# Differential attention inside a fused encoder trunk: the short sequence's transposes in one PSUM bank, ScalarE's and VectorE's order at the turn of the head, and head 0's first scores between the halves of a product

## The chip, the cores and the metric

One NeuronCore of one Trainium2 chip runs the whole program. The metric is device time in microseconds (us). The kernel is written by hand in Bass: each engine (TensorE, VectorE, ScalarE, GpSimd, and SyncE for DMA) has an instruction list of its own, executed in the order written, and the lists meet only at semaphores.

## The reference, cut to what matters

```python
for i in range(DEPTH):                    # DEPTH = 2
    xn = rmsnorm(h, norm_mix[i])
    h = h + (mlstm_mixer if i % 2 == 0 else diff_attn)(xn, ...)
    h = h + swiglu(rmsnorm(h, norm_ffn[i]), ...)

# diff_attn: 8 heads, each with two components of width 64, values of width 128
q = partial_rope(_rms_f32(q, g_q)) * 64 ** -0.5 ;  k = partial_rope(_rms_f32(k, g_k))
p = softmax(q @ k.T)                      # per head and component
o = (p[:, 0] - lam * p[:, 1]) @ v         # per head
y = (_rms_f32(o, g_sub) * (1 - lambda_init)) ... @ w_out
```

Two sequences run through it, of 512 and of 256 tokens, each with 16 meta tokens in front, all in fp32. The change is in the second mixer, the differential attention.

## The kernel before, in words

The program runs in five stages: the mLSTM mixer, its FFN, the attention's projections and heads, its output projection, and the second FFN. Every matrix product splits its fp32 factors into a high and a low part and takes three passes of matmuls.

**Projections.** Queries, keys and values of the heads come from 84 numbered products (`MIX_ORDER`, m = 0 to 83), grouped in sevens, one seven for the keys and values of a head ("kv", i) and one for the queries of two heads ("q", i). A product is 12 matmuls of 128x128 by 400 columns, a half product is 6. `mix_product` does one or a half of one. GpSimd makes the low part of a product's weights (`mix_parts`) up to four products ahead; ScalarE (`mix_copy`) or VectorE (`mix_add`) takes each result out of PSUM, and the next product of the same bank waits for that.

**Heads.** The products are laid between the parts of the heads: those of head g = hd + 1 run inside head hd. `HALVES[hd]` says how many half products stand at each of 13 places (0 to 12) of TensorE's list of a head; `places_in` deals them out and `beside(place)` issues them. Products 0 to 16 run ahead of head 0; 14 to 16 (`N_FIRST` to `N_FIRST + N_AHEAD - 1`) are already of head 1.

A head works on six tiles of 128 queries. Tiles 0 to 3 are of the long sequence (528 keys), 4 and 5 of the short one (272 keys). A tile i passes through:

1. TensorE, `attn_scores(hd, odd, i)`: scores of both components into banks 0 to 2. The tiles share these banks, so it waits until `exps` of the tile before has read them (`probs_ready`).
2. VectorE, `maxima(i)`: a maximum and a scaled negative of it (`nb_ready`).
3. ScalarE, `exps(i)`: two exponentials, each with its sum (`probs_ready`).
4. VectorE, `combine(i)`: the difference of the two softmaxes (`a_ready`).
5. TensorE, `turn_attention(i)`: transposes of it, 128 keys at a time, into bank 4, and the 16 left over into columns 0 to 127 of bank 5 (`a_turned`). Columns 128 to 255 of bank 5 are `acc_o`, the output of the tile; so it first waits until VectorE has read the output of the tile before (`o_ready`).
6. ScalarE, `turned(i)`: two copies out of PSUM (`at_ready`).
7. TensorE, `attend(i)`: times the values, into `acc_o`. VectorE, `output(i)`: scaled out of PSUM (`o_ready`). ScalarE, `squared(i)`: sum of squares.

Beside that, TensorE turns the values of the head (`turn_values`, two parts, each followed by ScalarE's `values`), the roots for the keys of the next head (`turn_key_roots`, two parts, read by VectorE's `normalise_k`, whose end is `kn_ready`), and the finished output of the head before (`turn_output`, two parts, after ScalarE's `scale_output`, read by `deliver`). ScalarE takes square roots once in a head (`output_roots`, `key_query_roots`) between `exps(4)` and `exps(5)`.

The turn of the head is the end of TensorE's list of a head that is not the last:

```python
attend(hd, odd, 3)
beside(9)
turn_key_roots(hd + 1, 0); turn_attention(hd, 4); beside(11); turn_key_roots(hd + 1, 1)
attend(hd, odd, 4); attn_scores(hd + 1, even, 0); turn_output(hd - 1, even, 0); beside(12)
turn_output(hd - 1, even, 1); turn_attention(hd, 5)
# next head: attn_scores(hd + 1, .., 1); attend(hd, .., 5)
```

Of the kernel before, what the change touches and what calls it, by code (L numbers as in the profile page):

```python
# [28 lines left out]
P = 128  # L29
# [265 lines left out]
def sums_before(m):  # L295
# [11 lines left out]
EVEN, ODD = (2, 2, 1, 3, 2, 4, 2, 2, 1, 1, 0, 1, 1), (2, 2, 1, 3, 2, 3, 1, 2, 1, 1, 0, 1, 1)  # L307
HALVES = ((2, 1, 1, 2, 2, 4, 2, 2, 1, 1, 0, 1, 1), ODD, EVEN, ODD, EVEN, (2, 2, 1, 3, 2, 2, 1, 1, 0, 1, 0, 1, 0),
          (2, 2, 1, 3, 2, 1, 0, 1, 0, 1, 0, 1, 0))
# [114 lines left out]
def trunk(nc, x_prompt, x_sample, meta_tokens, norm_mix, norm_ffn, m_w_in, m_b_gate, m_g_head, m_w_out,  # L424
# [3 lines left out]
    with ctx:  # L428
# [755 lines left out]
        def _(pe):  # L1184
# [487 lines left out]
            def turn_attention(hd, i, first):  # L1672

                if not (first and i == 0):
                    pe.wait_ge(o_ready, hd * NQ + i)
                pe.wait_ge(a_ready, hd * NQ + (i + 1))
                for q, j in enumerate(OF_SEQ[Q_SEQ[i]]):
                    sz = TILES[j][2]
                    dst = ps[:, 4, q * P:(q + 1) * P] if sz == P else ps[0:sz, 5, 0:P]
                    mm = pe.transpose(dst, prob(i, 0)[:, q * P:q * P + sz], ident)  # L1680
                mm.then_inc(a_turned, 1)

            def attend(hd, odd, i):

                pe.wait_ge(at_ready, hd * NQ + (i + 1))
                if i == 0:
                    pe.wait_ge(va_ready, hd * 3 + 3)
                js = OF_SEQ[Q_SEQ[i]]
                for q, j in enumerate(js):
                    mm = pe.matmul(acc_o, at[:, i % 2, q, :], va[:, odd, j, :],  # L1690
                                   start=(q == 0), stop=(j == js[-1]), skip_group_check=True)
                mm.then_inc(o_done, 1)
# [87 lines left out]
            for m in range(N_OPENED, N_FIRST + N_AHEAD):  # L1780
                small = key_sums(0) if m == 9 else query_sums(0) if m == N_FIRST else ()
                for f in mix_product(MIX_ORDER[m], small=small):
                    f()
# [6 lines left out]
            attn_scores(0, 0, 0, first=True)  # L1790
# [47 lines left out]
        def _(ve):  # L1838
# [693 lines left out]
            def head(hd):  # L2532
# [64 lines left out]
                combine(hd, 4)  # L2597
                if short:
                    mix_add(("kv", g, 4))
                maxima(hd, odd, 5)  # L2600
                normalise_k(g, even, kx, 0)
                output(hd, odd, 3)
                if not odd and not short:
                    mix_add(("q", i + 1, 4))
                invert_query_roots(g, even)
                normalise_k(g, even, kx, 1)
                if short:
                    split_y(1)

                combine(hd, 5)  # L2610
                output(hd, odd, 4)
                maxima(g, even, 0)
# [81 lines left out]
            lambda_ready()  # L2694
            mix_add(("kv", 1, 3))
            maxima(0, 0, 0)
# [15 lines left out]
        def _(sc):  # L2712
# [518 lines left out]
            def turned(hd, i):  # L3231
# [3 lines left out]
                sc.activation(at[0:META, i % 2, full, :], ps[0:META, 5, 0:P], ACT.Copy).then_inc(at_ready, 1)  # L3235
# [19 lines left out]
            def head(hd, first=False, last=False):  # L3255
# [17 lines left out]
                elif short:  # L3273
                    mix_copy(("kv", g, 0))
                elif full:
                    mix_copy(("kv", g, 2))
# [55 lines left out]
                turned(hd, 3)  # L3332
                exps(hd, odd, 5)
                if odd and g + 1 < D_HEADS - 1:
                    mix_copy(("kv", g + 1, 0))

                squared(hd, odd, 3)
                if not first and not last:
                    scale_output(hd - 1, even)
# [3 lines left out]
                turned(hd, 4)  # L3343
                if last:
                    deliver(hd - 1, 0)
                squared(hd, odd, 4)
                if not first and not last:
                    deliver(hd - 1, 0)
                if not last:
                    exps(g, even, 0)  # L3350
                if not first:
# [21 lines left out]
            exps(0, 0, 0)  # L3373
            sc.wait_ge(attn_zeroed, 2)
# [38 lines left out]
```

## Time and profile before

| | |
|---|---|
| median of 3 runs | 1924.34 us (1920.27 to 1926.14) |
| the profiled execution | 1917.3 us |
| its span, first to last instruction | 1915.5 us |
| TensorE busy | 1851.5 us (97%) |
| GpSimd, VectorE, ScalarE busy | 1315.5, 1273.4, 937.7 us |
| mean granted TensorE clock | 0.989 of full |

The span is one execution of the profiler; the program's own time lies 1.8 us above it. An engine's share is a mean over all five stages, so what one place in the heads is worth is read from that place: which wait of TensorE's list ends there, and what ended it.

### The profile page before, as it was taken

The numbers are of one execution on the slowest core, as the hardware profiler recorded it, in microseconds if no ns is written. First come the engines' busy times: TensorE is split into PE (matmuls) and PEld (weight loads), VectorE is DVE, ScalarE is ACT, GpSimd is POOL, SyncE is SP. The second block draws the span as 40 slices with busy tenths as digits, with TensorE's granted clock in tenths as the row PEclk, the third lists the DMA queues.
The fourth block names the chain that finished last, engine by engine and source line by source line (L and its number), as shares of the span: only waits on it lengthen the run. The fifth ranks groups of instructions, "written<-read, shape, count | busy, mean of one in ns | idle before, by whom it ended". The sixth has DMA issues, their size and how long they took to land. (4 is left out here: it accounts for less than half of the span.)

```text
span 1915.5 us, 31447 instructions
## 1 busy us (share of the span) xinstructions
PE 1851.5 (97%) x10741; PEld 1743.8 (91%) x10741; DVE 1273.4 (66%) x2089; ACT 937.7 (49%) x2028; POOL 1315.5 (69%) x1729
## 2 busy tenths in 40 slices
PE   9999999999999999999889999988999999999999
PEld 8888888999999999998778787876889999999998
DVE  6757557778585756568765766665587675757573
ACT  6444344355444444446534555555465454544453
POOL 4453553677787777887587787772458787887885
PEclk9999999999999999999889999998999999999999
DMA  7889997458798977944355768664324435353534
GB/s 262 269 232 243 225 249 204 131 135 211 207 264 217 258 199 226 274 147 131 93 102 114 148 115 159 118 125 101 97 81 127 130 113 147 99 155 100 154 113 130
DMA packets 382827, 316.29 MB, mean 165 GB/s; under 512 B 15003, under 2 KB 323006, under 8 KB 382422
## 3 DMA queue, kind: packets, MB, share of 16 engines
q1 hardware_dynamic: 352128, 244.36, 42.3%
q0 software_dynamic: 28416, 69.21, 20.2%
q8 instruction: 82, 1.34, 0.3%
q10 hardware_dynamic: 2134, 0.82, 0.2%
q14 instruction: 67, 0.55, 0.1%
HBM read 305.44 MB, written 147.32 MB: 236 GB/s over the span
## 5 line engine op out<-in xcount | busy, mean ns | idle before, releaser
L1289 PE MATMUL ps<-sx,wh 128*128 128x400 f32 (+1 forms) x2044 | 530.4, 340 | 0.9 <-POOL wl L1127 0.5
L1127 POOL TENSOR_TENSOR wl<-raw,wh 128x256 fp32r<-128x256 f32 (+1 forms) x432 | 357.4, 858 | 96.3 <-ACT wh L2737 94.9
L1289 PEld LDWEIGHTS ps<-sx,wh 128*128 128x128 f32 x2044 | 373.1, 188 | 3.3 <-ACT gt L2752 1.1
L1289 PE MATMUL ps<-sx,wl 128*128 128x400 f32 (+1 forms) x1022 | 347.6, 340 | 0.0
L1127 POOL TENSOR_TENSOR wl<-raws,wh 128x256 fp32r<-128x256 f32 x328 | 281.7, 903 | 90.2 <-ACT wh L2737 89.7
L1054 POOL CAST wh<-raw 128x256 fp32r<-128x256 f32 x156 | 66.0, 464 | 257.9 <-PE ps L1204 183.4
L1289 PE MATMUL ps<-fx,wh 128*128 128x400 f32 (+1 forms) x904 | 235.5, 342 | 3.9 <-POOL wl L1127 3.5
L2114 DVE TENSOR_TENSOR h<-h,ps 128x400 f32<-128x400 f32 (+1 forms) x280 | 154.0, 559 | 126.6 <-PE ps L1289 126.6
L1537 PE MATMUL ps<-sx,wh 128*128 128x400 f32 x672 | 202.2, 376 | 12.3 <-issue 5.4
L2737 ACT ACTIVATE wh<-raw 128x512 fp32r<-128x512 f32 (+2 forms) x268 | 142.4, 535 | 101.7 <-PE ps L1289 86.9
L1289 PEld LDWEIGHTS ps<-sx,wl 128*128 128x128 f32 x1022 | 191.9, 188 | 0.0
L2737 ACT ACTIVATE wh<-raws 128x512 fp32r<-128x512 f32 (+2 forms) x202 | 108.3, 537 | 156.0 <-PE ps L1289 148.7
L1289 PEld LDWEIGHTS ps<-fx,wh 128*128 128x128 f32 x904 | 164.2, 188 | 5.4 <-DVE h L2114 4.8
L1289 PE MATMUL ps<-fx,wl 128*128 128x400 f32 (+1 forms) x452 | 153.7, 340 | 0.0
L1537 PEld LDWEIGHTS ps<-sx,wh 128*128 128x128 f32 x672 | 124.9, 198 | 19.2 <-issue 11.5
L1289 PE MATMUL ps<-sx,w5h 128*128 128x400 f32 (+1 forms) x532 | 138.3, 341 | 0.3 <-ACT gt L2752 0.3
L1058 POOL TENSOR_TENSOR wl<-raw,wh 128x256 fp32r<-128x256 f32 x156 | 129.0, 857 | 3.3
L1537 PE MATMUL ps<-sx,wl 128*128 128x400 f32 x336 | 122.5, 365 | 0.0
L3228 ACT ACTIVATE wk<-ps,nb,qkr 128x528 f32<-128x528 f32 (+1 forms) x96 | 68.4, 717 | 103.0 <-DVE nb L2487 103.0
L1127 POOL TENSOR_TENSOR w5l<-raw,w5h 128x256 fp32r<-128x256 f32 x112 | 94.3, 864 | 26.0 <-ACT w5h L2737 25.9
L1204 PE MATMUL ps<-xh,wh 128*128 128x272 f32 (+2 forms) x384 | 102.5, 345 | 0.0
L1204 PE MATMUL ps<-xl,wh 128*128 128x272 f32 (+2 forms) x384 | 101.4, 341 | 0.0
(399 smaller groups left out, 4205.5 us busy)
## 6 DMA issues: line engine op xcount, KB each, us to landing
in_sums<-in_ffn_w_in_dram SPq DMA_DIRECT2D x16, 1536.0 KB, 11.0
raw<-in_sums SPq DMA_DIRECT2D x96, 256.0 KB, 3.1
in_sums<-in_ffn_w_in_dram SPq DMA_DIRECT2D x16, 1280.0 KB, 7.4
raw<-in_ffn_w_in_dram SPq DMA_DIRECT2D x80, 256.0 KB, 3.0
raws<-in_sums SPq DMA_DIRECT2D x80, 256.0 KB, 3.0
raw<-out_sums SPq DMA_DIRECT2D x120, 128.0 KB, 2.6
raws<-in_ffn_w_in_dram SPq DMA_DIRECT2D x52, 256.0 KB, 3.2
raw<-in_m_w_in_dram SPq DMA_DIRECT2D x24, 512.0 KB, 5.5
```

What stands on the lines that cost most here:

```text
L1054: ins = pool.tensor_copy(wh[:, slot, c], raw[:, slot, c])
L1058: ins = pool.tensor_tensor(wl[:, slot, c], raw[:, slot, c], wh[:, slot, c].bitcast(F32), ALU.subtract)
L1127: ins = pool.tensor_tensor(slot_of(n, 1)[:, c], raw_of(n)[:, c], slot_of(n, 0)[:, c].bitcast(F32), ALU.subtract)
L1204: mm = pe.matmul(out, w[:, slot, k * P:(k + 1) * P], x(k)[:, a:b], start=(k + q == 0), stop=(k == k_tiles - 1 and q == 2), skip_group_chec ...
L1289: mm = pe.matmul(product_bank(layer, s, j), slot_of(n, low_w)[:, k * P:(k + 1) * P], x, start=(j in OPENS and k + q == 0), stop=(k == tile ...
L1537: mm = pe.matmul(ps[:, mix_bank(kind, i, j), 0:HT], mix_weight(m, low_w)[:, p * P:(p + 1) * P], sx[0][:, p * NPROD + j, low_x, :], start=( ...
L2114: ve.tensor_tensor(part, part, product_bank(layer, s, j), ALU.add if result_of(s, j)[0] >= 4 else ALU.subtract).then_inc(out_read, 1)
L2737: sc.activation(slot_of(n, 0)[:, 0:columns], raw_of(n)[:, 0:columns], ACT.Copy).then_inc(prod_hi, 1)
L3228: sc.activation(prob(i, c)[:, 0:keys], scores_of(i)[:, c, :], ACT.Exp, bias=nb[:, i, c:c + 1], scale=qkr[:, odd, 2 * i + c:2 * i + c + 1], ...
```

## The change

- `turn_attention`: the 16 left-over keys of the short sequence's tiles (4 and 5) go into bank 4 beside the others (columns 256 to 383); bank 5 takes only those of the long sequence. Tiles 4 and 5 no longer wait for `o_ready` there; `attend` of tiles 4 and 5 waits for it instead. `turned` reads from the new place.
- `HALVES`: place 9 is empty; its half product goes to place 11, and what stood at 11 goes to place 12, which lies behind `attn_scores(hd + 1, .., 0)`. In heads 0 to 4 place 12 has two halves instead of one; in heads 5 and 6 it has one instead of none.
- ScalarE at the turn: `turned(4)` ahead of `exps(5)`; `scale_output` directly behind `squared(3)`, the copy of ("kv", g + 1, 0) behind it; `deliver(0)` and `exps(g, 0)` ahead of `squared(4)`. In the last head the order stays as it was.
- VectorE at the turn: `normalise_k` part 0 ahead of `maxima(5)`, part 1 behind `output(3)`; `maxima(g, 0)` ahead of `combine(5)` and `output(4)`; the addition of ("q", i + 1, 4) at the very end; in head 6 the addition of ("kv", g, 4) behind `maxima(5)` and `split_y(1)` behind the query roots.
- Head 0: `attn_scores(0, 0, 0)` stands between the halves of product 15, no longer behind product 16. ScalarE's copy of ("kv", 1, 2) stands behind `exps(0, 0, 0)`, no longer behind `exps(0, .., 1)`; VectorE's `maxima(0, 0, 0)` stands ahead of the addition of ("kv", 1, 3).

```diff
-EVEN, ODD = (2, 2, 1, 3, 2, 4, 2, 2, 1, 1, 0, 1, 1), (2, 2, 1, 3, 2, 3, 1, 2, 1, 1, 0, 1, 1)
-HALVES = ((2, 1, 1, 2, 2, 4, 2, 2, 1, 1, 0, 1, 1), ODD, EVEN, ODD, EVEN, (2, 2, 1, 3, 2, 2, 1, 1, 0, 1, 0, 1, 0),
-          (2, 2, 1, 3, 2, 1, 0, 1, 0, 1, 0, 1, 0))
+EVEN, ODD = (2, 2, 1, 3, 2, 4, 2, 2, 1, 0, 0, 1, 2), (2, 2, 1, 3, 2, 3, 1, 2, 1, 0, 0, 1, 2)
+HALVES = ((2, 1, 1, 2, 2, 4, 2, 2, 1, 0, 0, 1, 2), ODD, EVEN, ODD, EVEN, (2, 2, 1, 3, 2, 2, 1, 1, 0, 0, 0, 1, 1),
+          (2, 2, 1, 3, 2, 1, 0, 1, 0, 0, 0, 1, 1))
...
             def turn_attention(hd, i, first):
-                if not (first and i == 0):
+                if i < 4 and not (first and i == 0):
                     pe.wait_ge(o_ready, hd * NQ + i)
                 pe.wait_ge(a_ready, hd * NQ + (i + 1))
...
-                    dst = ps[:, 4, q * P:(q + 1) * P] if sz == P else ps[0:sz, 5, 0:P]
+                    dst = ps[0:sz, 4, q * P:(q + 1) * P] if q < 4 else ps[0:sz, 5, 0:P]
...
             def attend(hd, odd, i):
                 if i == 0:
                     pe.wait_ge(va_ready, hd * 3 + 3)
+                elif i > 3:
+                    pe.wait_ge(o_ready, hd * NQ + i)
...
             for m in range(N_OPENED, N_FIRST + N_AHEAD):
                 small = key_sums(0) if m == 9 else query_sums(0) if m == N_FIRST else ()
+                if m == N_FIRST + 1:
+                    mix_product(MIX_ORDER[m], 0, KP // 2)
+                    attn_scores(0, 0, 0, first=True)
+                    mix_product(MIX_ORDER[m], KP // 2)
+                    continue
...
-            attn_scores(0, 0, 0, first=True)
...
# VectorE, head(hd), from combine(hd, 4)
                 combine(hd, 4)
+                normalise_k(g, even, kx, 0)
+                maxima(hd, odd, 5)
                 if short:
                     mix_add(("kv", g, 4))
-                maxima(hd, odd, 5)
-                normalise_k(g, even, kx, 0)
                 output(hd, odd, 3)
+                normalise_k(g, even, kx, 1)
+                invert_query_roots(g, even)
+                if short:
+                    split_y(1)
+                maxima(g, even, 0)
+
+                combine(hd, 5)
+                output(hd, odd, 4)
                 if not odd and not short:
                     mix_add(("q", i + 1, 4))
-                invert_query_roots(g, even)
-                normalise_k(g, even, kx, 1)
-                if short:
-                    split_y(1)
-
-                combine(hd, 5)
-                output(hd, odd, 4)
-                maxima(g, even, 0)
...
# VectorE, ahead of head 0
+            maxima(0, 0, 0)
             mix_add(("kv", 1, 3))
-            maxima(0, 0, 0)
...
# ScalarE, turned(hd, i)
-                sc.activation(at[0:META, i % 2, full, :], ps[0:META, 5, 0:P], ACT.Copy).then_inc(at_ready, 1)
+                short = ps[0:META, 5, 0:P] if full == 4 else ps[0:META, 4, full * P:(full + 1) * P]
+                sc.activation(at[0:META, i % 2, full, :], short, ACT.Copy).then_inc(at_ready, 1)
...
# ScalarE, head(hd)
-                elif full:
+                elif full and not first:
                     mix_copy(("kv", g, 2))
...
                 turned(hd, 3)
+                if not last:
+                    turned(hd, 4)
                 exps(hd, odd, 5)
+                squared(hd, odd, 3)
+                if last:
+                    turned(hd, 4)
+                elif not first:
+                    scale_output(hd - 1, even)
                 if odd and g + 1 < D_HEADS - 1:
                     mix_copy(("kv", g + 1, 0))
-
-                squared(hd, odd, 3)
-                if not first and not last:
-                    scale_output(hd - 1, even)
                 if short:
                     split_y(1)
-                turned(hd, 4)
-                if last:
-                    deliver(hd - 1, 0)
-                squared(hd, odd, 4)
-                if not first and not last:
+                if not first:
                     deliver(hd - 1, 0)
                 if not last:
                     exps(g, even, 0)
+                squared(hd, odd, 4)
                 if not first:
                     deliver(hd - 1, 1)
...
# ScalarE, ahead of head 0
             exps(0, 0, 0)
+            mix_copy(("kv", 1, 2))
```

## Rows read from the trace of the kernel before

**Rows 1.** Stretches: busy time of TensorE, its loads, VectorE, ScalarE, GpSimd; clock; DMA.

```profile
985.00:1033.00 48.00, 43.59 (x254) 37.12 (x254) 28.27 (x56) 21.85 (x62) 35.80 (x51) 0.93 0.59 112
...
1500.00:1600.00 100.00, 100.00 (x579) 100.00 (x578) 64.53 (x93) 47.55 (x100) 80.77 (x97) 1.00 0.44 126
```

**Rows 2.** Timeline of TensorE around head 0's start: start, us, instructions, idle before.

```profile
964.81 0.61 PE L1537 MATMUL ps<-sx,wh 128*128 128x400 f32 x2
...
967.73 0.60 PE L1537 MATMUL ps<-sx,wh 128*128 128x400 f32 x2 [0.49 <-POOL wl L1118]
...
975.97 0.64 PE L1663 MATMUL ps<-kd,h 128*128 128x32 f32 x2 [4.62 <-ACT wk L3228]
...
986.26 1.04 PE L1537 MATMUL ps<-sx,wh 128*128 128x400 f32 x2 [3.22 <-ACT wk L2895]
...
994.52 0.30 PE L1663 MATMUL ps<-kd,h 128*128 128x32 f32 x2
```

**Rows 3.** Stretches, columns as in rows 1: behind two of the waits.

```profile
974.00:984.00 10.00, 7.06 (x22) 5.18 (x22) 4.89 (x10) 2.53 (x8) 8.92 (x16) 0.66 1.11 241
...
1032.50:1037.50 5.00, 5.00 (x22) 4.36 (x19) 4.73 (x10) 1.66 (x4) 1.36 (x2) 0.66 1.06 198
```

**Rows 4.** Timeline of VectorE ahead of head 0.

```profile
965.79 0.46 DVE L2480 TENSOR_TENSOR wk<-ps,wk 128x288 f32<-128x288 f32 x1
...
967.64 0.15 DVE L1978 TENSOR_SCALAR lam<-lam 128x1 f32<-128x1 f32 x1
...
972.69 1.54 DVE L2487 SCALAR_TENSOR_TENSOR nb<-mx,qkr 128x2 f32<-128x2 f32 x1
```

**Rows 5.** Timeline of ScalarE ahead of head 0 and in it.

```profile
965.33 1.28 ACT L3372 ACT_TABLE_LOAD   x1
966.62 0.20 ACT L3372 ACTIVATE lam<-lam 128x2 f32<-128x2 f32 x1
...
983.12 1.14 ACT L3211 ACTIVATE va<-ps,rt 128x128 f32<-128x128 f32 x4 [7.20 <-issue]
...
985.68 0.53 ACT L2895 ACTIVATE wk<-ps 128x400 f32<-128x400 f32 x1
```

**Rows 6.** Timeline of GpSimd: the low parts of products 18 and 22.

```profile
974.62 1.41 POOL L1118 TENSOR_TENSOR wl<-raw,wh 128x256 fp32r<-128x256 f32 x2
...
992.84 2.21 POOL L1118 TENSOR_TENSOR wl<-raw,wh 128x256 fp32r<-128x256 f32 x2
```

**Rows 7.** Timeline of TensorE at the turn from head 1 to head 2.

```profile
1068.91 1.38 PE L1690 MATMUL ps<-va,h 128*128 128x128 f32 x10 [0.42 <-ACT h L3235]
...
1073.25 0.55 PE L1680 MATMUL ps<-cst,wk 128*128 128x128 f32 x3 [1.43 <-DVE wk L2504]
...
1076.16 0.94 PE L1690 MATMUL ps<-va,h 128*128 128x128 f32 x6 [0.83 <-ACT h L3235]
1076.93 0.31 PE L1663 MATMUL ps<-kd,wk 128*128 128x32 f32 x2
...
1081.54 0.41 PE L1663 MATMUL ps<-kd,wk 128*128 128x32 f32 x2 [1.02 <-ACT wk L3228]
```

**Rows 8.** Timeline of VectorE at that turn: the end of `combine(4)`.

```profile
1070.33 0.59 DVE L2499 SCALAR_TENSOR_TENSOR wk<-wk,ratio 128x272 f32<-128x272 f32 x1
```

**Rows 9.** Timeline of ScalarE at that turn.

```profile
1068.88 1.28 ACT L3228 ACT_TABLE_LOAD   x1
1072.04 0.58 ACT L3228 ACTIVATE wk<-ps,nb,qkr 128x272 f32<-128x272 f32 x1 [1.88 <-DVE nb L2487]
...
1073.84 1.86 ACT L3220 ACTIVATE wk<-wk,rs 128x128 f32<-128x128 f32 x6
```

**Rows 10.** Group of TensorE, heads' stage: all transposes of `turn_attention`; idle before and its releaser.

```profile
L1680 PE MATMUL ps<-cst,wk 128*128 128x128 f32 (+1 forms) x208 | 31.6, 278 | 13.5 <-DVE wk L2504 13.5
```

**Rows 11.** Timeline of VectorE at the turn from head 5: the end of `combine(4)`.

```profile
1264.34 1.05 DVE L2499 SCALAR_TENSOR_TENSOR wk<-wk,ratio 128x272 f32<-128x272 f32 x1
```

**Rows 12.** Timeline of TensorE at that turn.

```profile
1268.16 0.55 PE L1680 MATMUL ps<-cst,wk 128*128 128x128 f32 x3 [3.34 <-DVE wk L2504]
```

## What the change should do to the time

> **What bounds the kernel now.** I read the page first: TensorE is busy 97% of the span, but that is a mean. The stretches tell where the other 3% lie: the second FFN has TensorE busy 100.00 of 100.00 us at the full clock, the first head 43.59 of 48.00 at 0.93 of it [rows 1]. So the FFN cannot give anything, and whatever the heads give reaches the end: behind them stands work that TensorE alone bounds. Then TensorE's timeline through the heads, for the waits in its list. Two kinds stand out.
>
> At head 0 there is nothing to do while the first tile goes through its chain. TensorE's first scores end at 971.35 (975.97 less 4.62); then it waits those 4.62 us for ScalarE's first exponentials, and later 3.22 us for ScalarE's copy of product 16 [rows 2]. That copy starts at 985.68 [rows 5] though its product was done at 970.1 (967.73 and 2.4): it stands in ScalarE's list behind the values and `exps(1)`. Behind these waits the granted clock falls to 0.66 of full as a mean over ten microseconds, that is, the lower of the two levels (1.2 GHz against 2.4) for most of them [rows 3]; the half product at 986.26 has its first pair in 1.04 us, the same pair takes 0.60 at full clock [rows 2].
>
> At the turn of each head, seven times, there are three or four short waits. In head 1: 0.42 us ahead of `attend(3)`, 1.43 ahead of the transposes of tile 4 (for VectorE's `output(3)`), 0.83 ahead of `attend(4)` (for ScalarE's `turned(4)`), 1.02 ahead of the next head's second scores (for ScalarE's `exps`) [rows 7]. The group of these transposes has 13.5 us of waits in all, put down to that output [rows 10]. All of tile 4's wait comes of a bank: its result was ready at 1070.92 [rows 8], TensorE could not write beside `acc_o` before 1073.2.
>
> **Part 1, the start of head 0.** I follow the new order with the old durations. Product 15 still starts at 964.81 (GpSimd's weights set that; I leave GpSimd's times as they are). A whole product takes 2.4 us (964.81 to 967.73 less the 0.49 wait) [rows 2], its half 1.1 to 1.2, so the scores could go at 966.0; they need the keys normalised, 965.79 + 0.46 = 966.25 [rows 4]. They take 1.4 us (970.0 to 971.35): 967.65. VectorE has finished its lambda at 967.79 [rows 4]; the maximum takes 1.3 (971.4 to 972.69) and its scaling 1.54, or 0.15 if it is as short as the small lambda operation [rows 4]: ready at 969.3 to 970.6. Exponentials 1.7 us (from the scaling's end at 974.23 to 975.97) [rows 2, 4]: 971.0 to 972.3. TensorE meanwhile does the other half of 15 and all of 16, until 971.0. So the second scores go at 971.0 to 972.3; before, 975.97. The wait of 4.62 becomes 0 to 1.3.
>
> Then a product (2.2) and four transposes (0.6): 975.2 to 976.5. The half product behind them needs two things. ScalarE's copy of product 16 is now the next thing behind the exponentials, done by 972.8. GpSimd's low part of product 18 ends at 974.62 + 1.41 = 976.03 [rows 6]. So it runs at 976.0 to 976.5, where it ran at 986.26. On to the third scores: half product to 977.6, the second turn of the values at 977.7 (it waits for ScalarE's first copy of the values, 1.14 [rows 5] behind the first transposes), a half product and the transposes of tile 0 to 980.0; product 19 needs the bank of product 17, whose copy stands behind `exps(1)` (1.7) and the second values (1.1) at ScalarE, so about 980.9; its 2.2 us end at 983.1. Before, the third scores went at 994.52 [rows 2]. Gain: 11.4 us. Of it 7.8 are the two waits, 1.5 to 2.5 come back as new ones, and the rest is the lower clock that I assume does not follow waits of about 1 us.
>
> Bounds: with no new wait at all the third scores would go at 980.8, a gain of 13.7. At the other end GpSimd: it is busy 9 of 10 us there [rows 3], and product 22's low part, done at 995.05 [rows 6], cannot come before 988.7 if GpSimd works without a pause from 980.7 (sums 3.5, two products' casts and low parts of 2.2 each). If TensorE leant on it as on the path, the gain would be 6.3. I take 11.4: product 22 is needed only at 993, at the fifth place.
>
> **Part 2, the turn, heads 0 to 6.** Head 1 again. `attend(3)` at 1068.91 as before, to 1070.05; the half product behind it is gone to place 12, the key transposes follow at once: 1070.6. Tile 4 is ready at 1070.92 [rows 8] and nothing else is asked: transposes 1070.95 to 1071.4, 1.9 us sooner. Half a product and the second key transposes: 1073.0. ScalarE copies tile 4 (two copies, 0.64) by 1072.1.
>
> Now the catch. ScalarE has its square-root table in; the load of the exponential one stood at 1068.88, hidden in the wait that ended only at 1072.04 [rows 9]. The load carries the line of `exps` and stands directly ahead of it in ScalarE's list; I take it to stay there. With `turned(4)` in front of `exps(5)` it then stands behind `turned(4)`: 1072.1 to 1073.4. `exps(5)` ends at 1074.75, not 1073.3. And `attn_scores(g, 0)` overwrites the banks that it reads. So TensorE, done with `attend(4)` at 1073.9 (its new wait for `output(3)`, 1073.2 in VectorE's new order, costs 0.2), waits 0.8 us and goes at 1074.8; before, 1076.93 [rows 7]. 2.1 sooner.
>
> From there to the next scores the chain is scores 1.3, maximum 1.45, `exps` 1.67: 4.5. ScalarE is not free in time: behind `exps(5)` it has a square (0.5), six scalings (1.86 [rows 9], less an overlap of 0.1), a copy in odd heads (0.5), half a delivery (0.7), so it starts at 1078.2 instead of 1077.6 and ends at 1079.9. TensorE's own list (scores, transposes, now two halves) ends at 1079.5. Scores at 1079.9, before 1081.54 [rows 7]: 1.6. The square of tile 4 and the second delivery, moved behind, hold `turned(5)` and so `attend(5)` by 0.3. Net 1.3.
>
> The same for the others: even heads have no copy there but a smaller lead (heads 2 and 4, 1.4), head 3 1.3, head 0 no scaling and no delivery (1.8). Head 5 has a wait of 3.34 there [rows 12]; its combine was late, at 1265.4 [rows 11], so 1.1 of it stays, and with the rest it gains 2.8. In head 6 `split_y(1)` of ScalarE and then VectorE stands ahead of the maximum and is later by the load; it keeps 0.5. Sum of seven: 1.8 + 1.3 + 1.4 + 1.3 + 1.4 + 2.8 + 0.5 = 10.5. Bounds: none of it, if `exps(5)` came 1.5 later still; and 22, if all the waits of rows 7 (3.7 us) went in six turns.
>
> The load's price decides. The one at 965.33 lasts 1.28 us and the next activation starts 0.01 behind it [rows 5]; I take 1.28. If it had to wait for ScalarE's pipe and cost as much again, `exps(5)` would come 1.3 later in each of seven turns and Part 2 would fall to 1.4. The Trainium skill (ScalarE: Activation LUTs, Step-by-step: what each stage is for) says that the compiler puts the load right before the activation that needs it, and that it costs about 2.7 us including the drain. On the place the trace agrees [rows 9]; the 2.7 no row here shows, and by it the sum below would be an estimated 13 us, not 23.
>
> The moved wait of tile 5 (from `turn_attention` to `attend`), the additions moved behind the maxima, and the short copy's new bank I put at nothing: their consumers stand a scores (1.3) or more behind. Without that cover each would cost its own 0.3 to 0.6 us a head.
>
> **Part 3, the clock.** Behind the turn of head 0 the clock is at 0.66 over 5 us [rows 3]: 3.4 us at half, which cost 1.7. Shorter waits may keep it up: 0 to 1.7, I take 1.
>
> **Sum.** 11.4 + 10.5 + 1 = 22.9. The profiled execution, 1917.3 (span 1915.5, 1.8 around it), would come to 1894.4. It lies 7.0 below the median of the three runs; the difference goes onto the median: 1924.3 - 22.9 = 1901.4.
>
> **Rivals.**
> *The load takes the turn back.* Part 2 gives 1.4, the sum is 13.8: 1910.5, or 1909 to 1914 with the start's spread. For it: the load is new on the path in all seven turns, and ScalarE's list from there to `turned(5)` has no pause that could take it up. Against: the 0.01 us behind the load [rows 5].
> *GpSimd holds the start.* Part 1 gives 6.3, the rest stays: 17.8, so 1906.5. For it: GpSimd busy 8.92 of 10 us there [rows 3]. Against: over the whole of head 0 it is busy 35.80 of 48.00 [rows 1], so it has room to run ahead.
> *Nothing measurable.* The first two at once and a half of the start's rest lost to waits that I don't see: 6 or less, 1919 and above. Against: the 3.22 us are a matter of the copy's place alone.
> *Slower: the clock.* The half product that left place 9 thins TensorE's work at the turn; if every turn then fell to the lower level, each stretch as in rows 3 costs 1.7 us. The gain is gone from 13 more stretches than now, two at each turn, and at 17 the time is 1930. Against: from `attend(3)` to the next scores TensorE was busy 5.8 of 8.0 us (the waits 1.43 and 0.83 taken off) [rows 7], and would be 4.5 of 5.9.
>
> **How the numbers follow.** The whole gain, 18 to 27 us, has 0.58: time 1897 to 1906. The load 0.17, GpSimd 0.10, nothing 0.07, slower 0.04, more than 27 (clock up throughout) 0.04. A difference under 0.3% (5.8 us) is about what a measurement can't tell from none here. Faster 0.89, same 0.07, slower 0.04. The range from 1893 to 1914 takes in the first three cases.
>
> **What would show it.** The first scores start near 966.3 and the wait of 4.62 shrinks below 1.5; the half product of 986.26 goes near 976 without a wait for the copy. At the turns, no wait for `output` ahead of tile 4's transposes; a table load between `turned(4)` and `exps(5)`; a new wait of about 0.8 us for `exps(5)` ahead of `attn_scores(g, 0)`. The FFN keeps its length. Wrong it would be if that new wait were 2 us or more, or if the clock at the start stayed at 0.66.

## The result, and the profile after

| | before | after |
|---|---|---|
| median | 1925.24 us (4 executions, 1920.27 to 1926.52) | 1898.29 us (4, 1897.63 to 1902.06) |
| ratio | | 0.9869, 95% from 0.9847 to 0.9891 |
| profiled execution | 1917.3 us, clock 0.989 | 1898.63 us, clock 0.995 |

Faster by 25 us by the ratio (0.0131 of 1925.24), 27 by the two medians. Predicted were 1901.4 (22.9 less); the time lies in the range and in the likeliest case. But from profile to profile it is only 18.7 us. The two numbers are the thread of what follows: between the profiles 4 us of the predicted sum (22.9 less 18.7) are missing, and 8 us (27 less 18.7) came in the timed executions that the profiles do not show.

The page of the changed kernel, its span and the busy time of the engines:

```profile
span 1896.8 us, 31454 instructions
...
PE 1845.0 (97%) x10741; PEld 1736.5 (92%) x10741; DVE 1278.3 (67%) x2089; ACT 937.8 (49%) x2028; POOL 1310.8 (69%) x1729
```

Its stretches, columns as in [rows 1]:

```profile
985.00:1033.00 48.00, 44.97 (x276) 38.23 (x274) 33.22 (x65) 23.72 (x70) 38.45 (x56) 1.00 0.70 132
974.00:984.00 10.00, 8.79 (x53) 7.39 (x52) 9.71 (x15) 5.55 (x16) 9.76 (x15) 1.00 0.98 216
1500.00:1600.00 100.00, 100.00 (x579) 99.83 (x578) 61.36 (x87) 48.68 (x100) 80.52 (x99) 1.00 0.46 134
...
1285.00:1295.00 10.00, 10.00 (x56) 8.97 (x56) 3.79 (x10) 4.68 (x13) 0.00 (x0) 0.66 0.66 149
```

The FFN is as it was. Behind head 0's start the clock is at 1.00, where it was at 0.66 [rows 3]; GpSimd is busy 9.76 of 10 us there. The lower of the two levels is still seen in heads 6 and 7 (0.66 as a mean over the stretch at 1285, in head 6).

TensorE's timeline at head 0's start, columns as in [rows 2], then its third scores in heads 0 and 1 and its last scores (those of the long sequence's last tile in head 7):

```profile
966.12 0.41 PE L1663 MATMUL ps<-kd,h 128*128 128x32 f32 x2 [0.16 <-DVE wk L2486]
...
971.00 0.41 PE L1663 MATMUL ps<-kd,h 128*128 128x32 f32 x2
...
976.50 0.60 PE L1537 MATMUL ps<-sx,wh 128*128 128x400 f32 x2 [1.22 <-POOL wl L1118]
...
982.15 0.30 PE L1663 MATMUL ps<-kd,h 128*128 128x32 f32 x2
...
1030.42 0.60 PE L1537 MATMUL ps<-sx,wh 128*128 128x400 f32 x2 [0.93 <-POOL wl L1118]
...
1032.69 0.30 PE L1663 MATMUL ps<-kd,h 128*128 128x32 f32 x2
...
1328.82 0.31 PE L1663 MATMUL ps<-kd,wk 128*128 128x32 f32 x2
```

The last scores of the kernel before:

```profile
1347.60 0.31 PE L1663 MATMUL ps<-kd,wk 128*128 128x32 f32 x2
```

The waits of 4.62 and 3.22 us are gone, and the third scores go at 982.15 instead of 994.52 [rows 2]: 12.4 us. The last ones are 18.8 us sooner. So the seven turns added only 6.4.

All engines at the turn from head 1, answering to [rows 7 to 9]:

```profile
1055.31 1.87 POOL L1098 TENSOR_TENSOR mix_sums<-raw 128x256 f32<-128x256 f32 x2
1055.65 2.10 DVE L2466 COPY key_roots<-qkr 128x1024 f32<-128x1024 f32 x1
...
1059.36 0.55 PE L1680 MATMUL ps<-cst,wk 128*128 128x128 f32 x3 [0.91 <-DVE wk L2505]
...
1060.50 1.28 ACT L3234 ACT_TABLE_LOAD   x1
...
1061.79 0.58 ACT L3234 ACTIVATE wk<-ps,nb,qkr 128x272 f32<-128x272 f32 x1
...
1061.84 0.91 PE L1692 MATMUL ps<-va,h 128*128 128x128 f32 x6 [0.38 <-DVE wk L2510]
...
1063.17 0.38 PE L1663 MATMUL ps<-kd,wk 128*128 128x32 f32 x2 [0.42 <-ACT wk L3234]
...
1068.43 0.55 PE L1680 MATMUL ps<-cst,wk 128*128 128x128 f32 x3 [0.84 <-DVE wk L2505]
```

Tile 4's transposes (1059.36) wait no more for `output(3)`, but 0.91 us for `combine(4)`. The table load stands where the prediction put it, between `turned(4)` and `exps(5)`, lasts 1.28 us, and the next activation follows 0.01 us behind it. The new wait for `exps(5)` ahead of the next scores (1063.17) is 0.42 us, not 0.8. A wait that the prediction did not have is the last: tile 5's transposes stand 0.84 us for `combine(5)`, now behind the next head's first maximum on VectorE.

The group that answers to [rows 10], and TensorE's half products:

```profile
L1537 PE MATMUL ps<-sx,wh 128*128 128x400 f32 x607 | 177.2, 365 | 6.0 <-POOL wl L1118 3.8 <-DVE v_raw L2035 2.0
...
L1680 PE MATMUL ps<-cst,wk 128*128 128x128 f32 (+1 forms) x208 | 31.2, 276 | 10.5 <-DVE wk L2505 7.2 <-DVE wk L2510 2.9
```

The releasers are told apart by line: L2510 is `output` (L2504 before), L2505 is `combine`. Of 13.5 us for the output 2.9 are left (one wait, tile 2 in head 6); 7.2 for combines are new. And TensorE now waits 3.8 us for GpSimd's low parts, 1.22 of them at head 0's start.

### The profile page after: what moved, and what is told of

It reads as the page before. It is cut to its first block, busy times and chain, and to the rows that moved or that the text cites. A ratio compares the mean times of both kernels' runs of the same rounds, so it can differ in the third digit from the quotient of the medians.

```text
span 1896.8 us, 31454 instructions
## 1 busy us (share of the span) xinstructions
PE 1845.0 (97%) x10741; PEld 1736.5 (92%) x10741; DVE 1278.3 (67%) x2089; ACT 937.8 (49%) x2028; POOL 1310.8 (69%) x1729
## 4 chain that ended last, share of the span: by engine, by line
PE 79%; DVE 7%; POOL 5%; ACT 4%; issue 2%; DMA 2%; ACTq 0%; SPq 0%; POOLq 0%; DVEq 0%
PE ps L1289 48%; PE ps L1204 16%; PE ps L1537 5%; PE ps L1470 3%; DMA raw<-in_d_w_in_dram 2%; POOL wl L1118 2%; PE ps L1692 2%; PE ps L1658 1%; POOL mix_sums L1098 1%; POOL wh L1114 1%; PE ps L1445 1%; PE ps L1680 1%; DVE mx L2491 1%; PE ps L1576 1%; DVE rstd L1864 1%
## 5 line engine op out<-in xcount | busy, mean ns | idle before, releaser
L1537 PE MATMUL ps<-sx,wh 128*128 128x400 f32 x672 | 197.0, 368 | 15.6 <-issue 6.6
```

The lines of the kernel that those rows point to most:

```text
L1537: mm = pe.matmul(ps[:, mix_bank(kind, i, j), 0:HT], mix_weight(m, low_w)[:, p * P:(p + 1) * P], sx[0][:, p * NPROD + j, low_x, :], start=( ...
```

## The experiments

Times are medians, with the ratio to the kernel before on the same chip and its 95% interval. The kernel before had medians of 1924.89, 1924.02 and 1925.43 us in the three sets (17, 23 and 17 executions). "Clock" is the mean granted TensorE clock of an execution.

**1 and 2. Each part alone.** Kernel 1 is the kernel before with the start of head 0; kernel 2 the changed kernel without it:

```diff
+                if m == N_FIRST + 1:          # kernel 1 has these, kernel 2 not
+                    mix_product(MIX_ORDER[m], 0, KP // 2)
+                    attn_scores(0, 0, 0, first=True)
+                    mix_product(MIX_ORDER[m], KP // 2)
+                    continue
...
+            exps(0, 0, 0)
+            mix_copy(("kv", 1, 2))
```

> The kernel before with the start of head 0 alone (first scores inside product 15, its copy next on ScalarE, the maximum ahead of the addition); the turns are as before. If the parts add, as the prediction had it: the third scores of head 0 go 11 to 13 us sooner than before, every later scores by the same amount within 0.5 us, and the time falls by 11.5 to 13 us. Rival: the turns' waits take a part of it back, because GpSimd's weights and their loads do not come sooner; then the offset against before shrinks from head to head, and the time falls by 6 to 9 us.

> The changed kernel with the start of head 0 as before; the turns alone are new. If the parts add: 6 to 7 us sooner than before at the last scores of head 7, about 1 us of it a head, nothing ahead of 1020 us, and the time falls by 6 to 7 us. Rival: the turns are worth the 10.5 us of the prediction by themselves, and what is missing from them in the changed kernel was lost because the start came sooner and GpSimd's weights did not; then 9 us or more.

Measured: start alone 1914.46 us, 0.9954 (0.9935 to 0.9972); turns alone 1906.39 us, 0.9915 (0.9896 to 0.9933). The product of the two ratios is 0.9869, that of the whole change: in the times the parts add. By these ratios the start is worth 8.9 us and the turns 16.4. The traces, last scores of the start alone and then of the turns alone:

```profile
1345.61 0.31 PE L1663 MATMUL ps<-kd,wk 128*128 128x32 f32 x2
```

```profile
1337.47 0.31 PE L1663 MATMUL ps<-kd,wk 128*128 128x32 f32 x2
```

Executions do not all reach head 0 at the same time; where one is said to enter later than another, its first scores come later by that much. The turns alone win 10.1 us against the profile of before, 11.3 from its own third scores on (995.73 against 994.52): the rival's number, and near the prediction's 10.5. The changed kernel has 6.4 on the same way. It took 346.67 us where the turns alone took 341.74, and of this difference of 4.9 us 3.1 are waits and 1.8 TensorE's busy time (320.01 against 318.20). That the turns lose 5 us because the start came sooner, as the rival has it, fits these two traces but is not shown: each is one execution, a second one of the changed kernel took 350.63 us (experiment 9), and in the ratios the parts add, with intervals that leave room for some 6 us.

The start alone has its 10.3 at the third scores (984.19; it entered 2.0 us later than the changed kernel) and in this execution only 2.0 at the end. GpSimd did not take the rest: TensorE waits 0.5 us for it behind the third scores. From there to the last scores the kernel took 361.42 us, 8.3 more than the profile of before. Of these, 2.9 are busy time (322.82 us for 319.95), at a lower clock, and 5.5 are waits, the most of them for ScalarE's exponentials (12.1 us for 8.2); why these were longer in this execution stays open. Its stretches, columns as in [rows 1]:

```profile
1165.00:1175.00 10.00, 7.85 (x37) 5.50 (x37) 7.38 (x13) 4.59 (x13) 7.91 (x12) 0.83 0.77 136
...
1255.00:1265.00 10.00, 5.45 (x28) 4.68 (x28) 7.31 (x16) 4.62 (x15) 7.16 (x10) 0.76 0.76 146
```

The 12 executions of this kernel reach from 1907.52 us (clock 0.993) to 1923.09 (0.985). With the old turns the clock differs more from execution to execution, and the time with it (correlation -0.90); the five of the turns alone lie within 3 us (0.990 to 0.991).

**3 and 4. The two new waits of the turn.** `combine(5)` back ahead of the next head's first maximum; and the load moved into ScalarE's wait for tile 4:

```diff
-                maxima(g, even, 0)
-
                 combine(hd, 5)
+                maxima(g, even, 0)
                 output(hd, odd, 4)
```

```diff
                 turned(hd, 3)
                 if not last:
+                    sc.activation(small[:, 3:4], epsc, ACT.Exp)
                     turned(hd, 4)
```

> The changed kernel with combine(5) ahead of the next head's first maximum on VectorE again (output(4) stays behind it). If this order is what takes the turns' gain: the waits of 0.84, 0.84, 1.38 and 1.41 us ahead of tile 5's transposes go, the next scores come 0.4 to 0.6 us sooner in heads 1, 3, 5 and 6, and the time is 1.5 to 3 us below that of the changed kernel (about 1896). Rival: the next scores stand on the chain scores, maximum, exponentials; then the maximum comes 0.1 to 0.2 us later in each head and the time is 0 to 1.5 us above.

> The changed kernel with one more exponential, of one column, between turned(3) and turned(4) on ScalarE, so that the table's load stands in ScalarE's wait of about 4 us and not ahead of exps(5). Of the loads in the changed kernel only 0.1 to 0.7 us stick out behind the maximum of tile 5 (2.85 us in seven heads). If the load is what holds the turn, as the prediction had it: exps(5) starts within 0.05 us of that maximum, the wait of 0.42 us ahead of the next head's first scores goes, and the time is 2 to 3 us below the changed kernel. Rival: the turn stands on VectorE's and GpSimd's work ahead of tile 4; then exps(5) comes sooner and the next scores' wait moves elsewhere: within 1 us of the changed kernel.

Measured: 1900.15 us, 0.9878 (0.9859 to 0.9896), and 1896.34 us, 0.9865 (0.9843 to 0.9887). With `combine(5)` first, tile 5's waits in heads 1, 3 and 5 are gone, but by the third scores of the heads 0 to 5 that brought 0.9 us in all, and head 6 lost 1.8: there the second scores now wait for the exponentials.

```profile
1309.81 0.41 PE L1663 MATMUL ps<-kd,wk 128*128 128x32 f32 x2 [2.50 <-ACT wk L3234]
```

So that wait mostly stood beside the chain scores, maximum, exponentials: the rival. With the early load, ScalarE in head 1:

```profile
1054.92 1.28 ACT L3341 ACT_TABLE_LOAD   x1
...
1060.15 0.58 ACT L3234 ACTIVATE wk<-ps,nb,qkr 128x272 f32<-128x272 f32 x1 [0.99 <-DVE nb L2493]
```

`exps(5)` starts 0.03 us behind the maximum, the wait ahead of the next scores is gone, and the last scores are 3.6 us sooner than in the changed kernel (1325.26; it entered 0.3 us sooner). The load was on the path, with the 0.1 to 0.7 us a head by which it stuck out behind the maximum of tile 5 (2.9 in seven heads). The times of the two kernels overlap; but all four kernels with the early load (experiments 4, 8, 11 and 12) come from the first scores of head 0 to the third of head 6 in 301.0 to 302.8 us, the changed kernel in 305.0 and 308.4.

**5 and 10. The bank.** Kernel 5 is the changed kernel with the short transposes in the bank of `acc_o` again, kernel 10 the kernel before with the new bank alone:

```diff
-                if i < 4 and not (first and i == 0):      # kernel 5; kernel 10 the reverse
+                if not (first and i == 0):
                     pe.wait_ge(o_ready, hd * NQ + i)
...
-                    dst = ps[0:sz, 4, q * P:(q + 1) * P] if q < 4 else ps[0:sz, 5, 0:P]
+                    dst = ps[:, 4, q * P:(q + 1) * P] if sz == P else ps[0:sz, 5, 0:P]
```

> The changed kernel with the short transposes in the bank of acc_o again, and tile 4's and tile 5's transposes behind output(3) and output(4); all orders stay new. If the bank is what freed tile 4, as the prediction had it: a wait for output(3) of 1.5 to 2.3 us stands ahead of tile 4's transposes in each of seven turns, the next scores come 1 to 2 us later a head, and the time is 8 to 14 us above the changed kernel (1906 to 1912). Rival: the orders of VectorE and ScalarE carry the gain, and tile 4 waits for combine(4) and the normalised keys anyway: 0 to 4 us above.

> The kernel before with one edit of the turn alone: the short transposes of tiles 4 and 5 in their own bank, and the wait for the output moved to attend; all orders old. If the bank frees the turn by itself: no wait for the output ahead of tile 4's transposes, the next scores 1 to 2 us sooner a head, and the time falls by 10 us or more. Rival: the bank is needed but not enough, because ScalarE's copy of tile 4 still stands behind exps(5), a copy, the square and the six scalings; then the wait of 1.4 us moves from the transposes to attend(4), and the time is within 4 us of the kernel before.

Measured: 1920.63 us, 0.9990 (0.9979 to 1.0001), 23 us above the changed kernel by the ratios; and 1924.85 us, 1.0004 (0.9988 to 1.0021), nothing. TensorE in head 1, first kernel 5, then kernel 10:

```profile
1062.92 0.55 PE L1680 MATMUL ps<-cst,wk 128*128 128x128 f32 x3 [2.82 <-DVE wk L2508]
```

```profile
1068.73 0.49 PE L1680 MATMUL ps<-cst,wk 128*128 128x128 f32 x3
...
1073.31 1.21 PE L1692 MATMUL ps<-va,h 128*128 128x128 f32 x6 [2.50 <-ACT h L3238]
```

Without the bank, tile 4 waits 2.82 us for an `output(3)` that the new order of VectorE has put later. With the bank alone, tile 4's transposes go at once and `attend(4)` waits 2.50 us (0.83 before) for ScalarE's copy, which still stands behind `exps(5)` and the scalings. Neither half of the turn's edits gives anything without the other, and the orders without the bank take back most of what the start gives (0.9990, where the start alone had 0.9954).

**6. The half product back at place 9**, heads 0 to 4:

```diff
-EVEN, ODD = (2, 2, 1, 3, 2, 4, 2, 2, 1, 0, 0, 1, 2), (2, 2, 1, 3, 2, 3, 1, 2, 1, 0, 0, 1, 2)
+EVEN, ODD = (2, 2, 1, 3, 2, 4, 2, 2, 1, 1, 0, 1, 1), (2, 2, 1, 3, 2, 3, 1, 2, 1, 1, 0, 1, 1)
```

> The changed kernel with the half product behind attend(3) again in heads 0 to 4, where it stood before (0.95 us of TensorE work, taken from behind the next scores); heads 5 and 6 as changed. If moving it is worth its length on the path: the key transposes and tile 4 come 0.9 us later, the next scores too, and the time is 3 to 5 us above the changed kernel. Rival: it only fills waits that are there (for combine(4), 0.9 us in heads 1, 3, 5), and takes work from where TensorE waits for the exponentials: then even heads lose about 0.5 us, odd heads nothing, 0 to 2 us above. The clock, by the slower rival of the prediction: with more work at the turn it would fall less, and the time would be below.

Measured: 1911.70 us, 0.9940 (0.9916 to 0.9963): 14 us above the changed kernel by the ratios, more than either theory. TensorE and a stretch in head 1:

```profile
1069.55 0.55 PE L1680 MATMUL ps<-cst,wk 128*128 128x128 f32 x3 [3.15 <-DVE wk L2505]
```

```profile
1065.00:1075.00 10.00, 6.85 (x32) 4.97 (x32) 9.44 (x15) 4.58 (x13) 8.73 (x13) 0.83 0.72 126
```

Counted from head 1's third scores, the first scores of head 2 come 0.65 us later, for 0.95 us of work: place 9 is mostly on the path. But its third scores come 3.0 us later, because work is missing behind the first. There TensorE now waits 3.15 us for `combine(5)` (0.84 in the changed kernel), and the clock is at 0.83 in the stretch around it. Moved, the half product covers most of this wait.

**7. The waits filled.** The kernel before, with transposes that nobody reads:

```diff
+            def fill(n):
+                for k in range(n):
+                    pe.transpose(ps[:, 4, k % 4 * P:(k % 4 + 1) * P], ident, ident)
...
             def turn_attention(hd, i, first):
+                if i == 4 and hd < D_HEADS - 1:
+                    fill(8)
...
             attn_scores(0, 0, 0, first=True)
+            fill(24)
```

> The kernel before with transposes of the identity, whose results nobody reads, in TensorE's waits: 24 of them (about 3.4 us) in the wait of 4.62 us at head 0, 8 (about 1.2 us) in the wait ahead of tile 4's transposes in heads 0 to 6. No order and no dependence is changed, so without the clock nothing can be won: 1925, or a little more where a wait was shorter than its filling. If the waits cost twice, by themselves and by the lower clock behind them: the granted clock stays at 1.00 behind head 0's start, the third scores come 2.5 to 4 us sooner with no wait removed, the mean clock rises from 0.985 to 0.988 or more, and the time falls by 4 to 9 us.

Measured: 1918.45 us, 0.9967 (0.9952 to 0.9983), median clock 0.991 where the kernel before has 0.986. Work was added and nothing taken away, and it is faster by 6 us. At the start:

```profile
977.23 0.41 PE L1663 MATMUL ps<-kd,h 128*128 128x32 f32 x2 [1.84 <-ACT wk L3235]
...
984.73 0.63 PE L1537 MATMUL ps<-sx,wh 128*128 128x400 f32 x2 [3.22 <-ACT wk L2902]
...
990.40 0.30 PE L1663 MATMUL ps<-kd,h 128*128 128x32 f32 x2
```

The exponentials come as late as before (977.23; it entered 1.3 us later), and the wait of 3.22 us keeps its length. But the clock is at 1.00 from 970 to 1000, and TensorE's work between the waits and behind them is shorter for it: the pair at 984.73 takes 0.63 us instead of 1.04 [rows 2]. The third scores come 5.4 us sooner, the entry taken off, by the clock alone. The fillings at the turns are not seen to win anything: from the third scores to the last this execution took 357.91 us, against 353.08 in the one profiled execution of before, with 11.5 us of waits for exponentials instead of 8.2.

**8. The early load and head 6's addition** ahead of maximum 5 again:

```diff
+                if short:
+                    mix_add(("kv", g, 4))
                 maxima(hd, odd, 5)
-                if short:
-                    mix_add(("kv", g, 4))
                 output(hd, odd, 3)
```

> The changed kernel with the early load of the run before (one exponential of one column between turned(3) and turned(4)) and with the addition of product 81's kind (kv, 4) in head 6 ahead of maximum 5 on VectorE again. If the wait of 1.99 us of a half product for that addition holds head 6's turn: it goes, head 7's first long scores come 1 to 2 us sooner than with the early load alone (1300.16 less the offset of head 6), and the time is 1894 to 1896. Rival: maximum 5 and exps(5) come later by the addition (0.6 us) and take it back: 1896 to 1898.

Measured: 1898.32 us, 0.9878 (0.9858 to 0.9898). TensorE in head 6:

```profile
1297.60 0.63 PE L1537 MATMUL ps<-sx,wh 128*128 128x400 f32 x2 [1.15 <-DVE v_raw L2035]
...
1307.11 0.55 PE L1680 MATMUL ps<-cst,wk 128*128 128x128 f32 x3 [3.56 <-DVE wk L2505]
```

The wait for the addition shrinks from 1.99 to 1.15, the next one for `combine(5)` grows from 0.73 (with the early load alone) to 3.56. The rival: it is given back at once.

**9, 11 and 12. The changed kernel again, and a version below it.** Kernel 11 has the early load and `fill(16)` in head 6's wait of 2.90 us; kernel 12 also the fillings of heads 1, 3 and 5:

```diff
             def turn_attention(hd, i, first):
+                if hd == D_HEADS - 2 and i == 2:
+                    fill(16)
```

> The changed kernel once more, unchanged, beside the next three on one chip: 1897 to 1901, with a mean granted clock of 0.991 to 0.995 over its executions against 0.983 to 0.988 for the kernel before. If its profiled execution was a lucky one, the median lies at 1902 or above.

> The changed kernel with the early load, and with 16 transposes of the identity (about 2.3 us, read by nobody) in head 6's wait of 2.90 us ahead of the transposes of tile 2. If the clock falls because of that wait: the stretches from 1275 to 1300 us that had 0.66 to 0.84 of the full clock stay at 1.00, the last scores come 2 to 4 us sooner than with the early load alone, and the time is 1892 to 1894. Rival: the other waits of heads 5 and 6 bring the clock down all the same, one stretch later: 1895 to 1897.

> The run before with more filling: 5 transposes ahead of tile 4's in heads 1, 3 and 5 (their wait for combine(4) is 0.9 us) and 8 ahead of tile 5's in head 5 (wait 1.5 us). If the clock is what is left: up to 2 us below the run before, and the executions lie closer together. Rival: those waits are too short to bring the clock down and the filling is as long as they are; then 0 to 2 us above the run before.

Measured: 1900.03 us, 0.9869 (0.9849 to 0.9888), clock 0.991 to 0.994; 1895.99 us, 0.9848 (0.9828 to 0.9869); 1896.55 us, 0.9849 (0.9831 to 0.9866). The changed kernel has the same ratio again. Its second profiled execution took 1904.96 us (clock 0.991; the first 1898.63, 0.995). Of the 6.3 us between them 2.3 lie ahead of head 0, in a part that the change does not touch (the clock is at 0.83 from 900 to 910 us in the second, at 1.00 in the first), and 4.0 between the third and the last scores (350.63 us for 346.67): 2.3 of busy time and 1.6 of waits. Kernel 11's stretches:

```profile
1275.00:1285.00 10.00, 8.10 (x50) 6.95 (x48) 8.24 (x15) 3.30 (x9) 2.59 (x3) 0.81 0.70 129
1285.00:1295.00 10.00, 9.06 (x60) 7.98 (x58) 4.07 (x12) 6.16 (x15) 0.00 (x0) 0.85 0.27 72
```

One filling did not keep the clock up in head 6, as its rival said. Kernels 11 and 12 lie 4 us below the changed kernel, by ratios whose intervals overlap; the load's part is seen in the trace (experiment 4), that of the filling is not.

## Why the prediction was right, and which terms of it were not

**Part 1 held.** The prediction had the first scores near 966.3: they went at 966.12. The wait of 4.62 us was to shrink to 0 to 1.3: it is gone. The half product, forecast for 976.0 to 976.5 behind GpSimd's low part, went at 976.50 behind that wait. The third scores, forecast for 983.1, went at 982.15. The gain is 11.4 by the sum, 12.4 in the trace, and for the start alone 8.9 by the ratio (5.4 to 12.5). The part of it that was laid to the clock, some 5.6, is shown by filling the wait: 5.4 us are to be had without any wait removed.

**The load.** Its price of 1.28 us, with 0.01 behind it, is what it took at the turn too, so the rival that it takes the turn back is out, and the larger price that would have left 13 us of the sum was not paid. The sum laid the load wholly on the path (1.28 a head); the maximum of tile 5 is late as well, so only 0.1 to 0.7 us a head of it was.

**Part 2, the size.** The step that failed in the changed kernel is "Tile 4 is ready at 1070.92 and nothing else is asked": the durations of VectorE and GpSimd were left as they were, though Part 1 moves one against the other. In head 1 the copy of the roots, 0.69 us in four of seven heads, began inside two GpSimd additions (1055.31 to 1057.18) and lasted 2.10, where the kernel before had 1.07:

```profile
1068.62 1.07 DVE L2460 COPY key_roots<-qkr 128x1024 f32<-128x1024 f32 x1
```

So `combine(4)`, and with it tile 4, was ready 26.6 us behind the head's third scores instead of 25.3. The Trainium skill (SBUF — State Buffer, SBUF: two separate sides) has VectorE, for some of its instructions, share a pair of ports with GpSimd, and whoever is second blocks until the first is done. The trace fits that: the copy ended 0.57 us behind the additions. Turn by turn, by the third scores of the next head, the turns of heads 0 to 6 gave 0.6, -0.6, 2.0, -0.1, 0.8, 3.3 and 0.4 us, where the sum had 1.8, 1.3, 1.4, 1.3, 1.4, 2.8 and 0.5. The two that lost, heads 1 and 3, are those with the longest copies (2.10 and 1.63). In the second execution head 1 lost again (0.8, copy 2.27); in the turns alone, with copies of 0.80 and 0.69, heads 1 and 3 gained 0.4 and 0.8.

Behind head 0's turn GpSimd was late: waiting 8.22 us for a transfer, it got only 3.9 of the start's 12.4 us at its next sum (1020.65; 1024.55 in the kernel before). First the changed kernel, then the one before:

```profile
1020.65 1.43 POOL L1098 TENSOR_TENSOR mix_sums<-raw 128x256 f32<-128x256 f32 x2 [8.22 <-DMA raw<-in_d_w_in_dram]
```

```profile
1024.55 1.43 POOL L1098 TENSOR_TENSOR mix_sums<-raw 128x256 f32<-128x256 f32 x2 [5.07 <-DMA raw<-in_d_w_in_dram]
```

The low parts behind it then held TensorE in head 1 for 0.93 us (1030.42) and 0.50, and in head 5 for 0.69. That is the prediction's GpSimd rival, at another place than it stood and for less: 2.6 us with the 0.49 at 995.62. The turns alone gave 11.3 for the 10.5 of the sum, but with 3.2 at head 0's turn for the 1.8 forecast; with the start they gave 6.4. The place of `combine(5)` behind the maximum has no term in the sum, and it is a wait; leaving it out did no harm, since putting `combine(5)` back won nothing (experiment 3). One reading is off without weight: tile 4's transposes, put at 1070.95, would be 2.3 us sooner than 1073.25 [rows 7], not 1.9; nothing in the sum rests on it.

**Part 3, the clock, was the term that was mis-sized**, and with it the step "the difference goes onto the median". The 7.0 us by which the timed executions lay above the profiled one were taken for a surcharge that stays. In the kernel before they go with the clock. Over its 57 timed executions, those at a clock of 0.983 took 1924.92 to 1929.66 us, those at 0.988 1917.87 to 1923.02 (correlation -0.76); the profiled one had 0.989. The eight of the changed kernel have 0.991 to 0.995, and its profiled one (1898.63) lies within them. So the surcharge is gone. And the stretch behind head 0's turn that the 1 us was read from, at 0.66 before [rows 3], is at 1.00: between 950 and 1280 no ten microseconds of the changed kernel's first profile are below it. That the clock alone made it is not shown: a longer wait lengthens the time by itself as well as through the clock, and among the eight of the changed kernel the time does not follow the clock (correlation -0.20; those at 0.991 took 1897.55 to 1904.96 us).

An estimate of the clock's share: span times (1 - clock) is the most that the lower level can have cost in an execution, 27.7 us at before's mean of 0.9856, 14.2 at after's 0.9925. The difference is 13.5 of the 25 us. Of that, Part 1 had some 5.6 (11.4 less the two waits' 7.8, with 2 back as new ones) and Part 3 had 1 (0 to 1.7). It is no bound, because time at the lower level in which TensorE waits costs less than that, in either kernel. Filling the waits shows that the clock is a cause: 6 us without a wait or a dependence removed. How much of the 25 it is exactly, no run here separates, because each wait that goes takes its stretch of low clock with it.

The Trainium skill (TensorE: Matmul & The Clock Gate, HAM oscillation — how this bites in real kernels) tells of a kernel whose waits for DMA bring the clock to half in every pass. Here the clock is low behind waits of 1 to 5 us for other engines, and not in every execution: in head 6 of the changed kernel it is at 0.83 from 1270 to 1280 in one profiled execution and at 1.00 in the other.

**The slower rival had it the wrong way round.** The half product that left place 9 was to thin TensorE's work and bring the clock down; put back, it costs 14 us, with a wait of 3.15 us and 0.83 of the clock in head 1 where it is then missing.

So the total came out near by luck as well, by two errors of opposite sign: 4 us too much from the turns, and 8 us left out, for which the clock is the best explanation on record but not a measured one.

## What to carry to other kernels

A wait on TensorE can cost twice, by its length and by the lower clock that may follow; where the executions of one kernel lie 10 us apart, read the clock beside each time before the profiled one is taken as the base of a sum. When a start is moved by 12 us, ask of each engine and transfer whether it moves along: what stays behind becomes the next wait, and what slides under another engine's work can take longer (here 2.10 us for 0.69). Edits of a turn that hand the same tile on (bank, copy, order) are to be tried together: here neither the bank alone nor the orders without it were worth anything.

## What was not expected of the hardware

- Useless transposes in a wait made the kernel before faster by 6 us (0.9967), with the clock at 0.991 for 0.986.
- A copy of 128x1024 elements on VectorE took 0.69 us with GpSimd idle (head 6) and 2.10 us when it began inside GpSimd's additions (2.27 in the second execution of the changed kernel).
- One and the same kernel (before with the start alone) took 1907.52 to 1923.09 us in 12 executions, at clocks of 0.983 to 0.993. The changed kernel took 1897.55 to 1904.96 us at one and the same mean clock, 0.991.
